# Weights by plain loads, and squares added in pairs ahead of the ones-products

## The edit

The three weight matrices are loaded as float32 by plain transfers of SyncE's queue, into a staging area that is free at that time, and cast to bf16 by ScalarE (ten chunks) and VectorE (two). In SyncE's queue the order is x of group 0, the value weights, x of group 1, the key weights, the query weights. The first two groups run in another order: values of group 0, values of group 1, then the keys and queries of both. VectorE adds the two halves of each chunk of squares, bf16 into bf16, and TensorE makes one product by ones for each chunk where it made two.

```diff
--- before.py
+++ after.py
@@ -171,6 +171,8 @@
 
         def age():
             sums(old)
+            for q in young:
+                add("part", q)
             old[:] = young
             young[:] = []
 
@@ -191,36 +193,54 @@
         load(0)
         add("smalls")
         add("wld", 0)
+        load(1)
         add("wld", 1)
-        load(1)
         add("wld", 2)
         for c in range(4):
             sq(0, c)
             age()
         age()
         age()
+        for c in range(4):
+            add("wcast", 0, c, "act")
         for kc in range(8):
             scale(0, kc)
+
+        for r in range(4):
+            val(0, r)
+            sq(1, r)
+            age()
+        age()
+        age()
+        for kc in range(8):
+            scale(1, kc)
+        for c in range(4):
+            add("wcast", 1, c, "act")
+        for r in range(4):
+            val(1, r)
+        for c in range(4):
+            add("wcast", 2, c, "act" if c < 2 else "dve")
+        done = 0
+        for i, (g, h) in enumerate([(g, h) for g in range(2) for h in (0, 1, 2, 3, None)]):
+            key(g, h)
+            age()
+            for _ in range({8: 4, 9: 4}.get(i, 0)):
+                scale(2, done)
+                done += 1
+            if 2 <= i < 6:
+                sq(2, i - 2)
+        add("late_consts")
         early = list(range(9))
-        for g in range(NG):
+        for g in range(2, NG):
             ps = []
             for r in range(4):
                 ps += [("v", r), ("k", r)]
             ps += [("k", None)]
-            if g == 0:
-                ps = [("v", r) for r in range(4)] + [("k", r) for r in range(4)]
-            if g == 1:
-                ps = ps[:4] + [("q0",)] + ps[4:]
             if g == NG - 1:
                 ps = [ps[8]] + [ps[i] for i in (1, 0, 3, 2, 5, 4, 7, 6)]
 
             sq_at, sc_at = {}, {}
-            if g == 0:
-                sq_at = {4 + c: [(1, c)] for c in range(4)}
-            elif g == 1:
-                sq_at = {1 + c: [(2, c)] for c in range(4)}
-                sc_at = {7: (2, 4), 8: (2, 4)}
-            elif g == 2:
+            if g == 2:
                 sq_at = {c: [(3, c)] for c in range(4)}
                 sq_at.update({4 + c: [(4, c)] for c in range(4)})
                 sc_at = {5: (3, 2), 6: (3, 2), 7: (3, 2), 8: (3, 2)}
@@ -239,9 +259,6 @@
             done = {}
             i = 0
             for p in ps:
-                if p[0] == "q0":
-                    key(0, None)
-                    continue
                 if p[0] == "v":
                     val(g, p[1])
                 else:
@@ -267,12 +284,6 @@
                 if g >= 3 and i == 8 and early:
                     add("precast_early", early.pop(0), 4 * g - 1)
                 i += 1
-            if g == 0:
-                age()
-                age()
-                for kc in range(8):
-                    scale(1, kc)
-                add("late_consts")
         flush(0)
         assert not early and not young and not old and len(self.scaled) == 136
 
@@ -740,8 +751,8 @@
         x1_out = [sem(f"x1_out{i}") for i in range(6)]
         y_out = [sem(f"y_out{i}") for i in range(4)]
 
-        warm, ones_ok = sem("warm"), sem("ones_ok")
-        sq_x, r_mm, ln_x, rs_x, ht_ok = (sem(n) for n in ("sq_x", "r_mm", "ln_x", "rs_x", "ht_ok"))
+        warm, ones_ok, wc_a, wc_d = sem("warm"), sem("ones_ok"), sem("wc_a"), sem("wc_d")
+        sq_x, part_ok, r_mm, ln_x, rs_x, ht_ok = (sem(n) for n in ("sq_x", "part_ok", "r_mm", "ln_x", "rs_x", "ht_ok"))
         v_mm, v_ok = sem("v_mm"), sem("v_ok")
         kq_mm, sq_ok, ss_mm, ln_k, rn_ok, kq_ok = (sem(n) for n in ("kq_mm", "sq_ok", "ss_mm", "ln_k", "rn_ok", "kq_ok"))
         lam_d, lam_e, lam_ok = sem("lam_d"), sem("lam_e"), sem("lam_ok")
@@ -791,10 +802,12 @@
         xs = [[view(o + 4096 * c, [2, 512], F32) for c in range(4)] for o in (T0 + 40960, KV0 + 13 * GB)]
         xh, hh, rsh = view(KV0 + 12 * GB, [8, 256], F32), view(KV0 + 11 * GB, [8, 256], BF16), view(KV0 + 10 * GB, [256], F32)
         sqx = [view(KV0 + 15 * GB + 2048 * i, [2, 512], BF16) for i in range(3)]
+        parts = [view(T0 + 63488 + 1024 * i, [512], BF16) for i in range(2)]
         rs_row = view(T0 + 65536, [512], F32)
         sqs = [view(o, [512], BF16) for o in (T0 + 57344, T0 + 58368, T0 + 68608)]
         lnr = [view(T0 + 59392 + 2048 * i, [512], F32) for i in range(2)]
         hTh = view(T0 + 63488, [8, 256], BF16)
+        stgv = [view(KV0 + (5 + 2 * i) * GB, [8, 512], F32) for i in range(3)]
         lamv = view(T0 + 67584, [256], F32)
         subgv = view(T0 + 69632, [128], F32)
 
@@ -917,12 +930,15 @@
                     else:
                         if x_before(g) is not None:
                             e.wait_ge(ht_ok, scaled_at[(x_before(g), 2 * c + 1)])
-                        elif g == 1 and c == 0:
-                            e.wait_ge(w_in[1][1], 16)
                         e.dma_start(out=xs[x_set(g)][c], in_=xT[g * 128:(g + 1) * 128, c * 1024:(c + 1) * 1024].rearrange("p (k t) -> p k t", t=512)
                                     ).then_inc(x_in[x_set(g)][c], 16)
                 elif k == "smalls":
                     e.dma_start(out=small[:, 24:38], in_=smalls).then_inc(small_in, 16)
+                elif k == "wld":
+                    i = st[1]
+                    for c in range(4):
+                        e.dma_start(out=stgv[i][:, 2 * c:2 * c + 2, :], in_=w_qkv[i * 128:(i + 1) * 128, c * 1024:(c + 1) * 1024].rearrange("p (k c) -> p k c", c=512)
+                                    ).then_inc(w_in[i][c], 16)
                 elif k == "late_consts":
                     e.dma_start(out=lamv, in_=lam).then_inc(lam_in, 16)
                     e.dma_start(out=subgv, in_=subg).then_inc(subg_in, 16)
@@ -1084,7 +1100,7 @@
                         e.wait_ge(x_in[x_set(g)][c], x_use[g])
                         src = xs[x_set(g)][c]
                     if q >= 3:
-                        e.wait_ge(r_mm, q - 2)
+                        e.wait_ge(part_ok, q - 2)
                     e.activation(out=sqx[q % 3], in_=src, func=AF.Square).then_inc(sq_x, 1)
                 elif k == "rs":
                     n = st[1]
@@ -1097,6 +1113,10 @@
                     e.activation(out=row, in_=bank(6)[:, 0:w_], func=AF.Ln, scale=1.0 / D, bias=EPS).then_inc(ln_x, 1)
                     e.wait_ge(ln_x, n + 1)
                     e.activation(out=row, in_=row, func=AF.Exp, scale=-0.5).then_inc(rs_x, 1)
+                elif k == "wcast" and st[3] == "act":
+                    i, c, _ = st[1:]
+                    e.wait_ge(w_in[i][c], 16)
+                    e.activation(out=wm[i][:, 2 * c:2 * c + 2, :], in_=stgv[i][:, 2 * c:2 * c + 2, :], func=AF.Copy).then_inc(wc_a, 1)
                 elif k == "kq":
                     p = st[1]
                     e.wait_ge(kq_mm, p + 1)
@@ -1178,17 +1198,8 @@
         def pool_program(e):
             for st in PLAN.steps:
                 k = st[0]
-                if k == "wld":
-                    i = st[1]
-                    if i == 0:
-                        e.dma_start(out=cstv, in_=cst).then_inc(cst_in, 16)
-                    elif i == 1:
-                        e.wait_ge(x_in[0][3], 16)
-                    else:
-                        e.wait_ge(x_in[1][1], 16)
-                    for c in range(4):
-                        e.dma_start(out=wm[i][:, 2 * c:2 * c + 2, :], in_=w_qkv[i * 128:(i + 1) * 128, c * 1024:(c + 1) * 1024].rearrange("p (k c) -> p k c", c=512)
-                                    ).then_inc(w_in[i][c], 16)
+                if k == "wld" and st[1] == 0:
+                    e.dma_start(out=cstv, in_=cst).then_inc(cst_in, 16)
                 elif k == "precast_early":
                     n, vn = st[1:]
                     e.wait_ge(v_ok, vn + 1)
@@ -1239,7 +1250,13 @@
             e.memset(ones, 1.0).then_inc(ones_ok, 1)
             for st in PLAN.steps:
                 k = st[0]
-                if k == "scale":
+                if k == "part":
+                    q = st[1]
+                    e.wait_ge(sq_x, q + 1)
+                    if q >= 2:
+                        e.wait_ge(r_mm, q - 1)
+                    e.tensor_tensor(out=parts[q % 2], in0=sqx[q % 3][:, 0, :], in1=sqx[q % 3][:, 1, :], op=ALU.add).then_inc(part_ok, 1)
+                elif k == "scale":
                     g, kc = st[1:]
                     if kc == 0:
                         e.wait_ge(rs_x, stats.index(g) + 1)
@@ -1255,6 +1272,10 @@
                     else:
                         e.scalar_tensor_tensor(out=hTs[g % 2][:, kc, :], in0=xs[x_set(g)][kc // 2][:, kc % 2, :], scalar=g1, in1=rs_row,
                                                op0=ALU.mult, op1=ALU.mult).then_inc(ht_ok, 1)
+                elif k == "wcast" and st[3] == "dve":
+                    i, c, _ = st[1:]
+                    e.wait_ge(w_in[i][c], 16)
```

(20 more changed lines are left out.)

## What the kernel has to compute

```python
def rmsnorm(x, g):
    xf = x.astype(jnp.float32)
    y = xf * lax.rsqrt(jnp.mean(xf * xf, axis=-1, keepdims=True) + EPS)
    return (y * g.astype(jnp.float32)).astype(x.dtype)
...
def reference(x, norm1_g, w_in, gate_b, ...):
    B, S, D = x.shape                      # 2, 8192, 1024
    ...
    h = rmsnorm(x, norm1_g[l])
    proj = h @ w_in[l]
    u, q, k, v, gl = jnp.split(proj, splits, axis=-1)
    ya = causal_multiscale_pool(u, pool_w[l], pool_scale[l]) @ w_branch_a[l]
    q = rmsnorm(q.reshape(B, S, N_HEADS, 2, HEAD_DIM), q_norm_g[l])
    k = rmsnorm(k.reshape(B, S, N_HEADS, 2, HEAD_DIM), k_norm_g[l])
    v = v.reshape(B, S, N_HEADS, V_DIM)
    ...
    yb = differential_attention(q, k, v, lam, lambda_init, subln_g[l]) @ w_branch_b[l]
    g = jax.nn.sigmoid((gl + gate_b[l]).astype(jnp.float32)).astype(x.dtype)
    g = g.reshape(B, S, N_BRANCHES, D)
    merged = g[:, :, 0] * ya + g[:, :, 1] * yb
    x = x + merged @ w_out[l]
    h2 = rmsnorm(x, norm2_g[l])
    x = x + jnp.square(jax.nn.relu(h2 @ w_ff1[l])) @ w_ff2[l]
    return x
```

## The kernel as it stood

| | before |
|---|---|
| time, median of 3 runs | 1650.51 us (1649.8 to 1678.11) |
| the profiled execution's own time | 1654.07 us |
| span of its slowest core (core 2) | 1652.2 us |
| spans of the 8 cores | 1635.6 to 1652.2 us |
| PE (TensorE) busy | 1549.0 us, 94% |
| ACT (ScalarE) busy | 963.7 us, 58% |
| DVE (VectorE) busy | 600.6 us, 36% |
| POOL (GpSimd) busy | 76.8 us, 5% |
| chain that ended last, share of PE | 88% |

### One profiled run, no edit

One profiled execution on the slowest core, in us unless ns is written; L12 is line 12 of the kernel. 1 busy time (PEld: TensorE's weight loads), 2 busy tenths in 40 slices (PEclk: granted clock), 3 DMA queues, 4 the chain that ended last, 5 costly groups with the idle time before them and its releaser, 6 DMA issues.

```text
span 1652.2 us, 33247 instructions; the slowest of 8 cores (1635.6 to 1652.2 us)
## 1 busy us (share of the span) xinstructions
PE 1549.0 (94%) x11593; PEld 945.4 (57%) x11720; DVE 600.6 (36%) x1117; ACT 963.7 (58%) x1216; POOL 76.8 (5%) x134
## 2 busy tenths in 40 slices
PE   5899999899998998999999998889999999999999
PEld 1345555458887776777777676644444444444444
DVE  2556665520242432212212233455552151241321
ACT  3577877579998997888798886732131040230220
POOL 1000000000100000000100001001010000000000
PEclk9799999989999999999999999999999999999999
DMA  9556664246563304334642126466390211201102
GB/s 207 140 122 167 159 160 101 68 97 90 79 103 53 78 14 112 95 78 106 170 112 107 40 77 200 141 195 200 128 305 27 89 39 52 79 24 66 37 14 76
DMA packets 61789, 173.80 MB, mean 105 GB/s; under 512 B 22704, under 2 KB 23344, under 8 KB 59824
## 3 DMA queue, kind: packets, MB, share of 16 engines
q1 hardware_dynamic: 53648, 133.69, 26.4%
q0 software_dynamic: 7984, 37.98, 13.5%
HBM read 178.70 MB, written 48.89 MB: 138 GB/s over the span
## 4 chain that ended last, share of the span: by engine, by line
PE 88%; DMA 3%; issue 3%; ACT 3%; DVE 2%; SPq 0%; another core or an unknown queue 0%; DVEq 0%; ACTq 0%
PE psum L1555 14%; PE psum L1572 14%; PE psum L1666 13%; PE psum L1659 13%; PE psum L1508 7%; PE psum L1521 7%; PE psum L1615 6%; PE psum L1642 3%; PE psum L1628 3%; PE psum L1528 2%; ACT arena L1130 2%; PE psum L1602 2%; PE psum L1496 2%; DMA arena<-wch 1%; PE psum L1538 1%
## 5 line engine op out<-in xcount | busy, mean ns | idle before, releaser
L1130 ACT ACTIVATE arena<-psum,arena 128x1024 bf16<-128x1024 f32 (+3 forms) x640 | 603.9, 991 | 104.1 <-PE psum L1555 97.1
L1555 PE MATMUL psum<-arena 128*128 128x256 bf16 x2176 | 344.4, 274 | 22.4 <-ACT arena L1130 17.5
L1572 PE MATMUL psum<-arena 128*128 128x129 bf16 x4352 | 356.6, 221 | 5.1 <-DVE arena L1320 2.8
L1572 PEld LDWEIGHTS psum<-arena 128*128 128x128 bf16 x4352 | 298.3, 98 | 31.7 <-issue 11.2
L1555 PEld LDWEIGHTS psum<-arena 128*128 128x128 bf16 x2176 | 198.1, 98 | 122.6 <-issue 41.2
L1175 ACT ACTIVATE arena<-psum 128x512 f32<-128x512 f32 x128 | 76.0, 597 | 318.1 <-PE psum L1659 302.9
L1659 PE MATMUL psum<-arena 128*128 128x512 bf16 x1001 | 222.1, 379 | 1.2
L1666 PE MATMUL psum<-arena 128*128 128x512 bf16 x1004 | 220.6, 379 | 1.1
L1666 PEld LDWEIGHTS psum<-arena 128*128 128x128 bf16 x1024 | 100.2, 98 | 120.8
L1659 PEld LDWEIGHTS psum<-arena 128*128 128x128 bf16 x1024 | 99.7, 98 | 118.0
L1615 PE MATMUL psum<-arena 128*128 128x512 bf16 x512 | 136.4, 385 | 14.7 <-DMA arena<-wch 8.7
(11 more groups left out here) (93 smaller groups left out, 1082.5 us busy)
## 6 DMA issues: line engine op xcount, KB each, us to landing
arena<-xT SPq DMA_DIRECT2D x64, 512.0 KB, 4.9
arena<-wch SPq DMA_DIRECT2D x32, 768.0 KB, 4.7
w_b<-w POOLq DMA_DIRECT2D x32, 512.0 KB, 5.4
arena<-w_b SPq DMA_DIRECT2D x32, 512.0 KB, 11.3
arena<-x1s SPq DMA_DIRECT2D x32, 512.0 KB, 4.2
arena<-xown SPq DMA_DIRECT2D x32, 256.0 KB, 4.5
x1s<-arena POOLq DMA_DIRECT2D x32, 256.0 KB, 4.4
out<-arena SPq DMA_DIRECT2D x15, 512.0 KB, 2.9
```

The lines of the kernel that those rows point to most:

```text
L1130: e.activation(out=PT[t % NPT][:, c0:1024], in_=psum[:, 1024 * sp + c0:1024 * (sp + 1)], func=AF.Exp, scale=SCALE, bias=biasv[:, bc:bc + 1 ...
L1555: ins = e.matmul(bank(2 * sp + i // 2)[:, 256 * (i % 2):256 * (i % 2) + 256], lhsT=KTg[g][:, h, r * 128:(r + 1) * 128], rhs=Qz[idx % 2][:, ...
L1572: ins = e.matmul(bank(4 + a // 3)[:, 129 * (a % 3):129 * (a % 3) + 129], lhsT=PT[t % NPT][:, a * 128:(a + 1) * 128], rhs=Vg[g][:, r, h * V ...
```

## A guess before measuring

The prediction took TensorE to wait for data in the first 77 us and to be the bound in the rest of the projection. From 1650.5 us it took 13 for products and 13 for the start: about 1624 us, range 1612 to 1638.

## On the chip

The edit cost 1.3% of the run time.

The changed kernel takes 1672.22 us (median of 4 runs, 1669.6 to 1673.63) against 1650.51 us before: ratio 1.0133, 95% interval 1.0117 to 1.0149, so about 22 us slower. In some executions cores of one die run at a lower granted clock and take longer: the times here are medians of the others, but for the kernel with the additions moved, where two cores of one die were at 0.970 to 0.974 in six of ten executions for a reason that is open, both all ten and the other four are given.

A forecast was written before the change was run, and what follows sets the result against it.

The forecast's parts named there:

- each product by ones that falls away: Projection after the start: 64 of 128 products go at 0.215 us each, 13.8 us, of which about 13 should show.
- VectorE's idle third: Projection: VectorE's spare time was to hold 66 additions, 1.4 us in a group of some 18.
- strongest way to the other side: VectorE's order: additions ahead of evictions, late squarings hold TensorE, 0.7 us at each of 64, 45 us; about 1669 us.
- half of the 0.69 us: VectorE: an addition of 512 elements estimated at 0.35 us, from 0.69 us for multiplying 1024 bf16 elements.
- plain loads to bring group 2 forward by 13 us: Start: 10 MB at 287 GB/s in about 36 us, so group 2 begins at 60 to 68 us, not 76.8.

## Afterwards

### Why the prediction was wrong

The main cause: every second addition was placed in VectorE's order directly behind the eviction of a key piece, which comes late, and TensorE reaches the product by ones before the sum is there. Between 77 and 345 us it waited 22.1 us in 26 such waits, which did not exist before. In 14 of them VectorE had stood idle 1.06 us ahead of that eviction, for ScalarE's exponential; in 11 it was busy all the time since the square, with two scalings and two evictions. With only the additions moved ahead of the evictions of key and query pieces, the waits fell to 1.4 us in 3, the attention started 25.7 us earlier, and the kernel took 1654.68 us over ten runs, 1643.1 to 1646.1 us in four of them, instead of 1672.22 us.

Point by point:

- The prediction took the time of each product by ones that falls away off the end, 13 us in all. The count was right (64 for 128, 0.215 us each), the conclusion failed. It holds only if what remains starts without a wait. With the additions alone put into the kernel before, it was slower: 1674.18 us against 1649.91. Behind a wait a product also takes 0.38 us of the chain in place of 0.215. From 77 us on: 24 us of waits (22.1 + 1.7), about 4 us for 26 products at 0.165 us more, less 12 us for the 52 full and four half products saved there, makes about 16 us of the 18.7 us by which the attention started later. The rest of that, and some 3 us that the kernel loses behind the start of the attention, no run traces.
- It held that VectorE's idle third takes the additions in, and set the wait of TensorE for their sums at nothing in its sum. This is the step that failed. There was room on average: VectorE's busy time was the same in the kernel with the additions moved (623.8 and 624.0 us), and there the waits were nearly gone. A busy share says nothing of when an instruction gets its turn. In the timeline one square was done at 218.35 us, VectorE idled 1.06 us in front of an eviction, and the addition ran at 221.98; another was done at 214.66 us, and the addition came at 216.79 behind four instructions without a pause.
- Its strongest way to the other side was that additions stand ahead of evictions and a late square holds them up, 0.7 us at each of 64, which gave 1669 us. The queue and the size of one wait were about right, the order was the other way round: late evictions held additions, 0.85 us at each of 26. With the additions ahead of the evictions, which was the order feared, the loss went away. That 1669 us came near 1672.22 us is luck: it sets 45 us of waits against 26 us of gains, where the traces show some 28 us of losses and 12 us of saved products, and at the start under 1 us. The order was visible in the code: the addition is put into the plan after the step that contains the eviction. Reading there what stands ahead of each addition would have named the waits.
- It estimated an addition at half of the 0.69 us that twice the elements took, 0.35 us. It measured 0.417. It is a small miss: 66 times 0.07 is 4.6 us of VectorE's time.
- It expected plain loads to bring group 2 forward by 13 us. This term was mis-sized too. The loads did speed up, to 311 to 329 GB/s, and the first x was complete at 13.4 us instead of 17.0. But with the new start alone the kernel took 1647.73 us instead of 1649.91 (interval of the ratio 0.9972 to 1.0001), and the first value product of group 2 began at 70.97 us instead of 73.14; the 76.8 us that the prediction read as its beginning is that of the fifth. The sum took products at 0.215 us. In fact the first eight of each of the two groups come about 0.66 us apart, as VectorE scales x, and between 30 and 40 us the granted clock was 0.78, a mean of its levels of 2.4 and 1.2 GHz, after TensorE had idled 2.47 us and run single products.

The Trainium skill, "TensorE: Matmul & The Clock Gate", section "Architectural detail: the array is 16× 32×32, not 1× 128×128", says that the queues of ScalarE and VectorE are strictly first in, first out. The trace agrees: the addition whose square was done at 218.35 us ran only behind the eviction of 221.31. The same page, section "Single matmul latency", gives (398 + N)/2.4 ns for one matmul by itself, which for 512 columns is an estimate of 379 ns; the trace has 0.38 us, where the profile models a product's end. The Trainium skill's "VectorE: DVE Perf Modes", section "The TRN2 errata", gives an addition of two float32 tensors (N + 151)/0.96 ns; with N halved for bf16, an estimate by that page is 424 ns for 512 elements, and 417 were measured.

### What to carry to other kernels

When work moves to another engine, look up between which instructions of that engine it comes and what those wait for; idle share does not tell when its turn is. Put a short instruction whose result the bound engine needs soon ahead of evictions that hang on a third engine. A product that is saved is worth its time only while the products around it still come without a gap; each new wait also costs the overlap with the product ahead, here 0.165 us.

### What was not expected of the hardware

A product of 512 columns that follows a wait took 0.38 us of the chain against 0.215 in a row, so 26 waits cost about 4 us beyond their own length. With the new start alone the loads moved 311 to 329 GB/s between 10 and 40 us, by stretches of 10 us, while all eight cores loaded; before it was 161 to 287. These rates count a casting load by what it writes: on the profile's pages the move of the three weights of 2 MB adds 6.3 MB to the plain queue (133.69 to 139.99 MB) and takes only 3.1 MB from GpSimd's (37.98 to 34.84 MB), so the loads before were faster than they look. The kernel gained about 2 us by the new start, not clear of noise.
